# Setup and first modulation in one stage, weights asked for elsewhere, the latents' string spread by time, the last v sums on two engines

**Trace summary.** The page is one execution under the profiler, slowest core; times in us unless marked ns, Lnnn a source line. Parts: engine busy times, 40 slices in busy tenths (PEclk is TensorE's granted clock), DMA queues, the critical chain, the costliest instruction groups (busy, mean ns, idle before and its releaser), DMA issues. The chain is left out here.

```text
span 3688.2 us, 32744 instructions
## 1 busy us (share of the span) xinstructions
PE 2947.4 (80%) x10431; PEld 1726.3 (47%) x10431; DVE 1958.9 (53%) x4950; ACT 832.1 (23%) x1912; POOL 1711.3 (46%) x1540
## 2 busy tenths in 40 slices
PE   4978887868978997777897787878889668877777
PEld 2645666635445664334452232366666534322223
DVE  0213341388785676766556776213435366666662
ACT  1113321123221221212222222112332112222221
POOL 0000000147564676777777777600000177777775
PEclk7988998979889998888999999989998889999999
DMA  6764223579888999999999999933211499999997
GB/s 232 261 213 164 70 68 100 176 234 341 300 305 306 391 397 341 361 349 391 369 362 384 380 363 396 342 102 101 80 63 41 132 353 397 383 377 385 388 383 288
DMA packets 417155, 1020.60 MB, mean 277 GB/s; under 512 B 30674, under 2 KB 199898, under 8 KB 416346
## 3 DMA queue, kind: packets, MB, share of 16 engines
q0 software_dynamic: 221184, 805.40, 57.9%
q1 hardware_dynamic: 195762, 213.10, 17.9%
q10 hardware_dynamic: 40, 0.01, 0.0%
HBM read 1015.25 MB, written 3.15 MB: 276 GB/s over the span
## 5 line engine op out<-in xcount | busy, mean ns | idle before, releaser
L1755 PE MATMUL ps<-v_rows,diag 128*128 128x512 f32 x2752 | 1376.0, 631 | 383.8 <-DMA v_rows<-in_peer_v,chosen 370.3
L1687 POOL DMA_INDIRECT u_rows<-in_peer_u,chosen x768 | 846.9, 1103 | 1651.9 <-DVE chosen L1965 1224.2
L1858 DVE CUSTOM_DVE_ANT_0 u_rows<-u_rows,h_rows 128x1024 f32<-128x1024 f32 x768 | 934.2, 1220 | 468.1 <-DMA u_rows<-in_peer_u,chosen 427.9
L1755 PEld LDWEIGHTS ps<-v_rows,diag 128*128 128x128 f32 x2752 | 502.4, 197 | 1110.4 <-DMA v_rows<-in_peer_v,chosen 692.4
L1694 POOL DMA_INDIRECT v_rows<-in_peer_v,chosen x768 | 864.2, 1125 | 302.3 <-issue 159.6
L1459 PE MATMUL ps<-arena 128*128 128x256 f32 x1536 | 374.2, 400 | 37.7 <-DMA arena<-in_w_in 37.6
L1818 ACT ACTIVATE diag<-squares,coef 128x128 f32<-128x128 f32 x688 | 254.4, 397 | 635.4 <-PE ps L1755 454.2
L1459 PEld LDWEIGHTS ps<-arena 128*128 128x128 f32 x1536 | 306.1, 202 | 108.3 <-issue 56.1
L580 PE MATMUL ps<-arena 128*128 128x256 f32 (+1 forms) x896 | 211.5, 394 | 45.5 <-DMA gbias<-in_ml_gate_b 45.3
L580 PEld LDWEIGHTS ps<-arena 128*128 128x128 f32 (+1 forms) x896 | 169.6, 192 | 86.6 <-issue 56.7
L1725 PE MATMUL ps<-h,wq 128*128 128x256 f32 x768 | 194.1, 402 | 20.1 <-DMA wq<-in_peer_wq 13.4
(11 more groups left out here) (289 smaller groups left out, 2772.3 us busy)
## 6 DMA issues: line engine op xcount, KB each, us to landing
arena<-in_w_in SPq DMA_DIRECT2D x78, 1024.0 KB, 6.6
arena<-in_ada_w SPq DMA_DIRECT2D x40, 1024.0 KB, 5.5
wq<-in_peer_wq SPq DMA_DIRECT2D x48, 512.0 KB, 12.0
arena<-in_w_branch SPq DMA_DIRECT2D x24, 512.0 KB, 4.0
arena<-in_w_out SPq DMA_DIRECT2D x12, 1024.0 KB, 6.9
u_rows<-in_peer_u,chosen POOLq DMA_INDIRECT x768, 6.6
v_rows<-in_peer_v,chosen POOLq DMA_INDIRECT x768, 6.6
ada_w<-in_ada_w SPq DMA_DIRECT2D x4, 2048.0 KB, 18.1
```

The lines of the kernel that those rows point to most:

```text
L1687: nc.gpsimd.indirect_dma_start(x.us[:, n % self.RU, :], None, self.u_rows, bass.IndirectOffsetOnAxis(x.chosen[:, w, q:q + 1], 0)).then_inc ...
L1755: ins = nc.tensor.matmul(m.ps[:, half, :], x.dg[:, (self.nth[v] - 1) % self.DIAG, :], x.vs[:, v % self.RV, half * BANK:(half + 1) * BANK], ...
L1858: nc.vector.tensor_tensor_reduce(u, u, x.ht, 1.0, 0.0, ALU.mult, ALU.add, x.dots[:, at:at + 1]).then_inc(self.u_dotted, 1)
```

**Starting point.**

| | before |
|---|---|
| time, median of 3 runs | 3684.89 us (3677.29 to 3708.21) |
| profiled execution: time, span | 3690.08 us, 3688.2 us |
| PE, DVE, ACT, POOL busy | 2947.4, 1958.9, 832.1, 1711.3 us |
| DMA rate, mean over the span; in the slices of pure gathering | 277 GB/s; 376 to 397 GB/s |
| setup and first modulation | 0 to 50 us |
| `alone`, layer 0 | 50 to about 610 us |
| `experts_beside` | about 610 to 2405 us |
| `alone`, layer 1; `experts` and store | about 2405 to 3688 us |
| waits of TensorE in 2380 to 2940 us: gates' bias; first gate weights; first output weights | 13.9; 10.1; 6.9 us |

**Task.**

```python
for l in range(DEPTH):
    mod_l = s_lat @ ada_w[l] + ada_b[l]
    mod_c = s_ctx @ ada_w[l] + ada_b[l]
    xc, xl = trunk_layer(xc, xl, mod_c, mod_l, ...)   # the context is dropped in the last layer
# inside trunk_layer
pc = modulate(xc, norm1, sh1_c, sc1_c) @ w_in
pl = modulate(xl, norm1, sh1_l, sc1_l) @ w_in
xl = xl + g1_l * merge_branches([ya_l, yb_l, yc_l, yd_l], gate_l, w_branch, w_out)
# merge_branches
acc = sigmoid(gl[:, :, 0]) * (ys[0] @ w_branch[0])
for i in range(1, N_BRANCH):
    acc = acc + sigmoid(gl[:, :, i]) * (ys[i] @ w_branch[i])
return acc @ w_out
# peer, for a block of 128 tokens; 128 rows of each table for every token
act = gelu(einsum('thkd,td->thk', u_tab[ib], hb))
return einsum('thk,thkd->td', gb * act, v_tab[ib])
```

**Modification.**

- The stages of setup and first modulation become one, `begin`. The small vectors and the constants are asked for first, then two of the four 2 MB loads of modulation weights, then the tokens, then the other two. The tokens' transposes stand between the two rounds of modulation on TensorE.
- In `alone` of layer 0 the modulation's 40 loads are issued by GpSimd's queue and not the sync engine's. The projection's first two loads wait for nothing (in `alone` and for the latents), the load of the gates' bias is issued by ScalarE, and TensorE waits for it only at the group that uses it. The first gate weights wait only for the projection's buffers, and the first output weights only for the gates' products.
- The string of the latents' mixers stands at ticks 28 to 270 of `Peer`, not 0 to 270, and its ticks are spaced by a table of costs.
- The last 20 v rows of each experts stage go alternately to TensorE and VectorE.

```diff
@@ begin, sync engine @@
+            sp.dma_start(crow[0:KD, :], d["c"].rearrange("o (k p) -> (o k) p", p=P)).then_inc(c_in, 16)
+            sp.dma_start(crow[KD:, :], d["c_ctx"].rearrange("(k p) -> k p", p=P)).then_inc(c_in, 16)
+            sp.dma_start(m.sq[:, :, :], d["k_square"].rearrange("(c p) n -> p c n", p=P)).then_inc(consts_in, 16)
             for j in range(4):
                 r, half = divmod(j, 2)
+                if j == 2:
+                    sp.dma_start(tok[:, 0:2, :], d["ctx"][0].rearrange("(b p) n -> p b n", p=P)).then_inc(tok_in, 16)
+                    sp.dma_start(tok[:, 2:4, :], d["x"][0].rearrange("(b p) n -> p b n", p=P)).then_inc(tok_in, 16)
                 sp.dma_start(raw[:, j, :, :], d["ada_w"][0].rearrange("(k p) n -> p k n", p=P)[
                     :, 4 * half:4 * half + 4, r * MROUND:(r + 1) * MROUND]).then_inc(m_ins[j], 16)
...
@@ Modulation @@
-    def sync(self, sp, i):
+    def gpsimd(self, pool, i):
         r, s = divmod(i, self.STEPS)
         if i == 0:
             for j in range(self.RING):
-                self.load(sp, j)
+                self.load(pool, j)
         if s < 4 and 4 * r + s + self.RING < 4 * len(self.rounds):
-            self.load(sp, 4 * r + s + self.RING)
+            self.load(pool, 4 * r + s + self.RING)
@@ Projection @@
+        self.freed = [(self.mult, self.first[-1]), (self.mult, self.n)]
+        self.last = (len(self.chunks) - 1) % 2
...
         if i == 0:
-            self.enter(sp)
+            for sem, n in self.room:
+                sp.wait_ge(sem, n)
             self.load(sp, 0)
             self.load(sp, 1)
-            sp.wait_ge(self.bias_zeroed, 1)
-            sp.dma_start(self.gbias[:, T:], self.bias).then_inc(self.bias_in, 16)
...
         if i == 0:
             self.enter(pe)
-            pe.wait_ge(self.bias_in, 16)
...
         if gated:
+            pe.wait_ge(self.bias_in, 16)
             nc.tensor.matmul(m.ps[:, bank, 0:n], m.sq[0:1, C_ONES, :], self.gbias[:, T + 16 - n:], start=True, stop=False)
...
     def scalar(self, act, i):
+        if i == 0:
+            self.enter(act)
+            act.wait_ge(self.bias_zeroed, 1)
+            act.dma_start(self.gbias[:, T:], self.bias).then_inc(self.bias_in, 16)
@@ Gates @@
         if c >= 2:
             sp.wait_ge(self.mult, 2 * (c - 1))
+        else:
+            for sem, n in self.room_for[c]:
+                sp.wait_ge(sem, n)
...
-            self.enter(sp)
@@ Peer @@
-        self.aided = 128 * aided
-        self.on_dve = [v < self.aided and v % 128 % 3 == 2 and v % 128 >= 8 for v in range(self.n)]
+        self.on_dve = [v % 128 % 3 == 2 and v % 128 >= 8 if v < 128 * aided else
+                       v >= self.n - self.LV and v % 2 == 0 for v in range(self.n)]
...
-        if r == 0 and 0 <= t and 128 * t < self.aided:
+        if r == 0 and 0 <= t < self.n // 128 and any(self.on_dve[128 * t:128 * t + 128]):
             self.used(dve, 128 * t + 127)
-            self.used(dve, 128 * t + 125)
+            self.used(dve, [v for v in range(128 * t, 128 * t + 128) if self.on_dve[v]][-1])
             nc.vector.tensor_tensor(x.ob, m.ps[:, 0:2, :].rearrange("p b n -> p (b n)"), x.ob, ALU.add
                                     ).then_inc(self.o_copied, 1)
@@ alone @@
-        gates = Gates(nc, sems, m, d["w_in"][l], f, ring, cut(arena, SIG, 32, T), (0, 1), proj.done, branch)
+        gates = Gates(nc, sems, m, d["w_in"][l], f, ring, cut(arena, SIG, 32, T), (0, 1), proj.done, branch,
+                      [[proj.freed[0]], [proj.freed[1]]], 1 - proj.last)
...
-                        [(branch.acc_done, len(STEPS)), (gates.mult, len(STEPS))] + lstm.done)
+                        [(branch.acc_done, len(STEPS)), (gates.mult, len(STEPS))] + lstm.done,
+                        [(gates.mult, len(STEPS))])
@@ experts_beside @@
+COST = {Norm: 2.0, Projection: 3.8, Heads: 1.6, Attention: 0.8, Mlstm: 0.8, Hyena: 3.3, Gates: 3.8, Branches: 1.0,
+        Merged: 3.8, Filters: 2.0}
...
 def cost(x):
-    return 3.0 if isinstance(x[0], (Projection, Gates, Merged)) else 1.0
+
+    return COST[type(x[0])]
...
-        first = weighed(string, 0, HEAD + 222, cost)
+        first = weighed(string, HEAD - 20, HEAD + 222, cost)
@@ build @@
-        setup(nc, m, d)
-        modulation(nc, m, d)
+        begin(nc, m, d)
```

More of the change, by code:

```diff
@@ L97 @@
     pass
[L100 to L156, removed]
@@ L198, in small_vectors, with begin @@
     ]
-def modulation(nc, m, d):
+def begin(nc, m, d):
     rows = [small_vectors(d, l) for l in range(LAYERS)]
@@ L207, in modulation @@
     with ExitStack() as ctx:
+        tok = ctx.enter_context(sbuf(nc, "tok", [P, NB, D], F32))
+        crow = ctx.enter_context(sbuf(nc, "crow", [2 * KD, P], F32))
+        craw = ctx.enter_context(sbuf(nc, "craw", [P, 2 * KD], F32))
+        cexp = ctx.enter_context(sbuf(nc, "cexp", [P, 2 * KD], F32))
         vrow = [ctx.enter_context(sbuf(nc, "vrow", [P, P], F32)) for _ in range(LAYERS)]
@@ L210, in modulation @@
         row = ctx.enter_context(sbuf(nc, "mod_row", [P, 2, MCH], F32))
-        (block, zeroed, vecs_in, vecs_turned, dve_own, m_mult, m_out, m_turned, m_placed, *m_ins) = (
-            ctx.enter_context(stage(nc, "zeroed", "vecs_in", "vecs_turned", "dve_own", "m_mult", "m_out", "m_turned",
-                                    "m_placed", *[f"m_in{r}" for r in range(4)])))
+        (block, consts_in, tok_in, c_in, tok_turned, c_turned, resid_by_act, c_exp, c_copied, c_done, dve_own, zeroed,
+         vecs_in, vecs_turned, m_mult, m_out, m_turned, m_placed, *m_ins) = (
+            ctx.enter_context(stage(nc, "consts_in", "tok_in", "c_in", "tok_turned", "c_turned", "resid_by_act",
+                                    "c_exp", "c_copied", "c_done", "dve_own", "zeroed", "vecs_in", "vecs_turned",
+                                    "m_mult", "m_out", "m_turned", "m_placed", *[f"m_in{r}" for r in range(4)])))
         @block.sync
         def _(sp):
+            sp.dma_start(crow[0:KD, :], d["c"].rearrange("o (k p) -> (o k) p", p=P)).then_inc(c_in, 16)
+            sp.dma_start(crow[KD:, :], d["c_ctx"].rearrange("(k p) -> k p", p=P)).then_inc(c_in, 16)
+            sp.dma_start(m.sq[:, :, :], d["k_square"].rearrange("(c p) n -> p c n", p=P)).then_inc(consts_in, 16)
             for j in range(4):
                 r, half = divmod(j, 2)
+                if j == 2:
+                    sp.dma_start(tok[:, 0:2, :], d["ctx"][0].rearrange("(b p) n -> p b n", p=P)).then_inc(tok_in, 16)
+                    sp.dma_start(tok[:, 2:4, :], d["x"][0].rearrange("(b p) n -> p b n", p=P)).then_inc(tok_in, 16)
                 sp.dma_start(raw[:, j, :, :], d["ada_w"][0].rearrange("(k p) n -> p k n", p=P)[
@@ L225, in _ @@
                 sp.dma_start(vrow[1][at:at + n, c0:c0 + w], src).then_inc(vecs_in, 16)
+        @block.tensor
+        def _(pe):
+            pe.wait_ge(consts_in, 16)
+            pe.wait_ge(c_in, 32)
+            nc.tensor.transpose(m.ps[:, 7, 0:2 * KD], crow[:, :], m.sq[0:2 * KD, C_ID, 0:2 * KD]).then_inc(c_turned, 1)
+            pe.wait_ge(c_done, 1)
+            for r in range(2):
+                for k in range(KD):
+                    if k % 4 == 0:
+                        pe.wait_ge(m_ins[2 * r + k // 4], 16)
+                    for q in range(MQ):
+                        ins = nc.tensor.matmul(m.ps[32 * q:32 * q + 32, 4 + r, 0:MCH], m.cond[:, k, :],
+                                               raw[:, 2 * r + k // 4, k % 4, q * MCH:(q + 1) * MCH], start=(k == 0),
+                                               stop=(k == KD - 1))
+                ins.then_inc(m_mult, 1)
+                if r == 0:
+                    pe.wait_ge(tok_in, 32)
+                    for k in range(KD):
+                        if k >= 4:
+                            pe.wait_ge(resid_by_act, k - 3)
+                        for b in range(NB):
+                            ins = nc.tensor.transpose(m.ps[:, k % 4, b * P:(b + 1) * P], tok[:, b, k * P:(k + 1) * P],
+                                                      m.sq[:, C_ID, :])
+                        ins.then_inc(tok_turned, 1)
+            for r in range(2):
+                pe.wait_ge(m_out, r + 1)
+                for b in range(MCH // P):
+                    ins = nc.tensor.transpose(m.ps[:, 6 + r, b * P:(b + 1) * P], row[:, r, b * P:(b + 1) * P],
+                                              m.sq[:, C_ID, :])
+                ins.then_inc(m_turned, 1)
+            pe.wait_ge(vecs_in, 16 * LAYERS * N)
+            pe.wait_ge(resid_by_act, KD)
+            for l in range(LAYERS):
+                nc.tensor.transpose(m.ps[:, l, 0:P], vrow[l][:, :], m.sq[:, C_ID, :]).then_inc(vecs_turned, 1)
         @block.scalar
@@ L233, in _ @@
                 act.dma_start(vrow[1][at:at + n, c0:c0 + w], src).then_inc(vecs_in, 16)
+            act.wait_ge(c_copied, 1)
+            nc.scalar.activation(cexp[:, :], craw[:, :], ACT.Exp, scale=-1.0).then_inc(c_exp, 1)
```

(49 more changed lines are left out.)

6 lines of the change are left out of this document (2 added, 4 removed).

**Forecast.** Three parts have different limits; TensorE, stopping only for weights, paces the stages without experts. Gains of 26 + 18 + 12 + 12 + 7 + 14 + 25 = 114 us gave 3570 us, range 3520 to 3635.

**Outcome.** Run time went down by 1.4%.

The changed kernel takes 3631.39 us, median of 4 runs (3619.56 to 3646.40), against 3681.61 us (3677.29 to 3708.21, 4 runs) of the kernel before. The ratio is 0.9863 with a 95% interval from 0.9825 to 0.9901: 1.4% faster, 50 us and not the 114 forecast. The profiled execution has a span of 3624.4 us, 63.8 us less than the one before, so it flatters the change by some 14 us.

A forecast was written before the change was run, and what follows sets the result against it.

The forecast's parts named there:

- Stages without experts: In the two stages without experts TensorE sets the pace and stops only for weights; earlier requests gain 68 us.
- The bias: Asking earlier for the gates' bias, waits of 14.0 and 13.9 us on TensorE: 26 us gain.
- The gates: Asking earlier for the first gate weights, waits of 13.4 and 10.1 us on TensorE: 18 us gain.
- The output weights: Asking earlier for the first output weights, waits of 6.6 and 6.9 us on TensorE: 12 us gain.
- The modulation: Moving the modulation's loads to another queue, out of line with the projection's, against a 22.7 us wait: 12 us gain.
- The strings: Starting the latents' string later and spreading it evenly brings gathers forward and fills idle DMA time: 25 us gain.
- strongest way to the other side: Squeezed string makes TensorE and VectorE late from 685 to 1500 us: costs some 150 us against 90 gained, 3745 us.
- The last v sums: Split over two engines, rows go from 1.73 to 1.35 us: 7 us in each experts stage, 14 in all.
- The start: First large weights, asked for at 18.30 us behind the setup, begin transferring at once but share bandwidth: 7 us gain.
- The likeliest case: Whole kernel at 3570 us, all gains added to 114 us.

**Why the prediction was wrong.**

The main cause of the measured 50 us is the earlier requests for weights and for the gates' bias. With them put back alone the changed kernel took 3687.91 us, 1.0008 of the kernel before (0.9986 to 1.0030); with them alone the kernel before took 3624.41 us, 0.9857 (0.9819 to 0.9895). The rest of the change nets nothing. The direction was forecast rightly, and so was the kind of gain, TensorE stopping less for weights; the sum of 114 us was more than twice the measured 50. The times show the total and what the requests are worth; the split below is read from one trace for each kernel, where the same code differs by up to some 14 us in a stage.

- **Stages without experts, 68 us forecast, 37 in the profiled pair, 30 with the requests alone.** This is the step that failed. It took TensorE to stop for weights only, where in layer 1 some 33 of its 69 us of waits were for results of other engines, and it added up the waits (bias 26, gates 18, output weights 12, modulation 12) as if each were a cost of its own. Removing one uncovered the next. All listed waits of TensorE together shrank by 30 us in the two stages (91.6 to 77.6 in layer 0, 69.2 to 52.8 in layer 1), and by 29 with the requests alone; what the profiled pair has above that is clock, told at the end.
  - The bias, 26 us forecast: TensorE's 13.9 us in layer 1 ended with the bias, but the last step of the norm, on ScalarE, had ended at 2419.58 us, only 7.4 us before TensorE went on at 2426.96. In between, at 2424.92 us, the projection's first weights had landed, so the bias alone was worth 2 us; the rest needed the earlier request for the weights too. The projection now starts 12.7 us into the stage and not 19.6, with 6.6 us spent on the norm. In layer 0 it starts 28.8 us in and not 31.1. That is 9 us in the two stages. Of the 26 us, 14.0 had been read from a wait that lies in the stage beside the experts.
  - The gates, 18 us forecast: in layer 0 the wait fell from 13.4 to 1.1 us. In layer 1 it stayed at 10.6 us, because the relaxed wait stands in the sync engine's queue behind the heads' wait for the whole projection. With the requests in the other order it fell to 0.5 us.
  - The output weights, 12 us forecast: this term held in size. Waits of 6.6 and 6.9 us became waits of 1.0 us for VectorE.
  - The modulation, 12 us forecast: with its loads on GpSimd's queue its waits on TensorE grew in layer 0's stage, from 35.0 us to 46.8. The first of them grew from 7.3 to 11.5 us for the most part because the projection's loads are now in flight beside it: with these asked for second it was 8.8. What made the others grow was not tried. The norm's last step on ScalarE stands behind the copy of the first round of modulation, so the norm's output comes later too, 28.7 us into the stage and not 23.8. The projection's first request leaves with the stage, at 40.70 us, and not 23.8 us into it. That took two edits: before, the six first modulation loads held the sync engine's queue until 70.52 us, and the request then stood until the norm's output at 73.73. The Trainium skill, "DMA: Bandwidth & Descriptors", section "Issuing engines are not separate DMA queues", says that issuing from several engines saves only sequencer time. The trace agrees as to transfers, which land after 6.0 us (median) and before after 5.5.
- **The strings, 25 us gain forecast, some 10 to 20 us loss in the traces.** This term has the wrong sign. The times allow it: with the requests put back, the kernel took 1.0008 of the time before although its start is 9 us shorter, so the strings cost some 12 us, as an estimate (4 to 20 with the interval). The forecast was that bringing the gathers forward and spacing the string by cost would fill idle DMA time. The first gather did come 60 us earlier in its stage, but TensorE carries the same work beside the gathers: the next 160 gathers took 643.5 us and not 597.3. The prediction had named this as its strongest way to the other side, at 150 us; it cost 46 in these gathers. The new place of the first string, late start and new costs together, is worth nothing: with the second string's old costs, the stage took 1796.8 us with it and 1795.2 with both strings as before. Its costs bring waits of their own among the gathers, 13.9 us for gate weights and 12.9 for branch weights, where the old place had 7.0 us and none over 5; so what the late start alone is worth stays open. The new costs of the second string are a loss: they put the projection's first request 3 us ahead of its use where a transfer beside the gathers takes 19.7 us, and TensorE stands 16.9 us with all v sums behind it. With the old costs there the wait was 3.6 us and that stretch 385.0 us, not 399.6.
- **Requests beside the experts, forecast only for the stages without them, 24 us measured.** The requests act in the stage beside the experts as well. TensorE waited there 14.0 and 7.5 us for the bias and up to 17.4 us at once for output weights. The first of these had been counted, but for layer 0's stage, whose own was 9.8 us. With the requests alone the stage beside the experts is 24 us shorter. This term was missing, and it made up for part of what the others lacked. Together the terms as measured are 30 to 37, 24, 9 and at most 2 us, less the 10 to 20 of the strings: 43 to 62, which holds the 50 of the medians.
- **The last v sums, 14 us forecast, at most 2 measured.** Behind the last u gather the two experts stages need 50.4 and 58.1 us, before 51.8 and 58.6. The failed step is the arrival of a row in 1.35 us, taken from the rate of dense gathering. With both engines adding, TensorE's rows come every 3.23 us ((3606.62 - 3577.53) / 9), so one row of either engine every 1.62 us, hardly less than the 1.73 of TensorE alone. Five buffers, each taken for a landing time of 6.5 us (median) and some 2 us of use, give 8.5 / 5 = 1.7 us a row as an estimate. That the number of buffers is the limit was not tried.
- **The start, 7 us forecast, 9.3 measured.** The one stage ends at 40.7 us and the two at 50.0. This term holds.

The measured 3631.39 us lies just inside the range of 3520 to 3635 us, and that owes something to luck: 24 us came from a stage for which no gain by the requests had been counted. The likeliest case was 60 us too low because it added all terms at their full size.

**What to carry to other kernels.**

A wait that the profile lists is worth at most the distance to what the same instruction needs next: before adding up waits, look for when the other inputs of the same instruction were there. A relaxed wait is worth nothing while another wait stands before it in the same queue, so read the order of requests, not only their conditions. And where one in-order engine serves both a weight-fed string and a gather, ask for weights by the time that a transfer takes under that load (here 20 us, and 6 elsewhere): one late request stops the gathers as well.

**What the runs showed that was not expected.**

TensorE's granted clock fell to half (0.50, that is 1.2 GHz) with no idle time before it. In the dense part of layer 1's stage before the change, the windows read (PE busy, PEclk, DMA share, GB/s):

```profile
2782.40:2787.40 5.00, 5.00 (x22) 1.00 0.01 2
2787.40:2792.40 5.00, 5.00 (x20) 0.73 0.00 0
2792.40:2797.40 5.00, 5.00 (x14) 0.50 0.00 2
2797.40:2802.40 5.00, 5.00 (x14) 0.50 0.00 0
2802.40:2807.40 5.00, 5.00 (x19) 0.91 0.00 0
```

And the timeline of TensorE around the fall:

```profile
2786.64 1.12 PE L996 MATMUL ps<-mk,arena 64*128 64x512 f32 x2
2787.70 0.88 PE L1014 MATMUL ps<-mv,arena 128*128 128x64 f32 x6
2788.51 0.91 PE L980 MATMUL ps<-arena 4*128 4x384 f32 x2
2789.34 0.52 PE L983 MATMUL ps<-squares 128*128 128x128 f32 x2
2789.67 1.04 PE L1007 MATMUL ps<-squares,arena 128*128 128x128 f32 x4
```

Ahead of the fall TensorE ran small matmuls of the mLSTM, some over 4 or 64 rows, back to back. Busy says here that the profile shows no gap between them. The Trainium skill, "TensorE: Matmul & The Clock Gate", section "Part 1: The HAM clock gate", says that the throttled state is the default and that activity releases it. The two levels of the rows agree with that. By that rule an engine that goes on working would keep its full clock; in these rows it did not, and here the rows decide.

Whether it falls varies from trace to trace with the same code. Of the five kernels whose stage of layer 1 has the changed code, two took 464.7 and 465.8 us with a mean clock of 0.93 and 0.94 in the 120 us of this stretch; three took 473.2 to 476.3 us at 0.87 to 0.90. The mLSTM's matmuls took 116.5 and 116.4 us from first to last in the two, 123.0 to 126.3 in the three, and 126.3 before the change. So some 10 of the 26 us that the profiled pair shows for this stage are the clock's, which is part of why the profiled pair shows 64 us and the medians 50. What sets it in one execution stays open.

Over whole runs the clock went with the requests. Its mean had a median of 0.926 in 20 runs of the kernel before (0.923 to 0.930) and in 10 with the requests put back, 0.932 in the 4 after the change (0.928 to 0.935) and 0.934 in 4 with the requests alone (0.931 to 0.937). One minus the mean, times the span, is the time lost to the half clock: 24 us less after the change than before, and 35 less with the requests alone. That is not a gain by itself, as the half clock costs nothing while TensorE waits. In the two stages without experts the requests alone cut this lost time by 14 us and the stages by 30.4, of which 29.2 are waits: there the clock gave about 1 us. For the stage beside the experts the runs do not separate the two.
